# Stick-breaking attention: two exponentials in one buffer, one clamp, one product for both weights

## The diff under test

Buffers e0 (4) and e1 (2) become ee (4, each with both g), w0 and w1 become ww, t1 goes (the product is written over e1's half of ee). One clamp covers both halves and is done in place; adding 1 is an operation of its own behind it; both weights are one product, whose second operand reads ab twice through a broadcast dimension. Both exponentials wait for the weights of four units before.

```diff
...
-        e0 = [sb(es2, f"e0_{i}", [128, 2, 512], BF16) for i in range(4)]
-        e1 = [sb(es2, f"e1_{i}", [128, 2, 512], BF16) for i in range(2)]
+        ee = [sb(es2, f"ee{i}", [128, 2, 2, 512], BF16) for i in range(4)]
         fb = [sb(es2, f"fb{i}", [128, 2, 512], BF16) for i in range(2)]
-        t1 = [sb(es2, f"t1_{i}", [128, 2, 512], BF16) for i in range(3)]
         pp = [sb(es2, f"pp{i}", [128, 2, 512], BF16) for i in range(2)]
         lb = [sb(es2, f"lb{i}", [128, 2, 512], BF16) for i in range(2)]
         ab = [sb(es2, f"ab{i}", [128, 2, 512], BF16) for i in range(2)]
-        w0 = [sb(es2, f"w0_{i}", [128, 2, 512], BF16) for i in range(2)]
-        w1 = [sb(es2, f"w1_{i}", [128, 2, 512], BF16) for i in range(2)]
+        ww = [sb(es2, f"ww{i}", [128, 2, 2, 512], BF16) for i in range(2)]
 
         d_kv = [signal(f"d_kv{i}") for i in range(NKV)]
         d_ck = signal("d_ck")
...
         def pe_values(n):
             r, t = units[n]
             lo = first_column(n)
-            T.wait_ge(v_w.h, v_w.at((n, 1)))
+            T.wait_ge(v_w.h, v_w.at(n))
             if is_first(n) and r:
                 T.wait_ge(v_ot.h, v_ot.at(r - 1))
-            for g, w in ((0, w0), (1, w1)):
+            for g in range(2):
...
-                                       rhs=w[n % 2][:, h2, lo:512], start=is_first(n) and g == 0, stop=is_last(n) and g == 1,
+                                       rhs=ww[n % 2][:, g, h2, lo:512], start=is_first(n) and g == 0, stop=is_last(n) and g == 1,
...
         def act_scores(n, g):
             lo = first_column(n)
             A.wait_ge(p_z.h, p_z.at((n, g)))
-            if g == 0:
-                if n >= 4:
-                    A.wait_ge(v_w.h, v_w.at((n - 4, 0)))
-                dst = e0[n % 4]
-            else:
-                if n >= 2:
-                    A.wait_ge(v_t.h, v_t.at(n - 2))
-                dst = e1[n % 2]
-            A.activation(out=dst[:, :, lo:512], in_=ZZ[:, g, :, lo:512], func=AF.Exp).then_inc(a_e.h, a_e.up((n, g)))
+            if n >= 4:
+                A.wait_ge(v_w.h, v_w.at(n - 4))
+            A.activation(out=ee[n % 4][:, g, :, lo:512], in_=ZZ[:, g, :, lo:512], func=AF.Exp).then_inc(a_e.h, a_e.up((n, g)))
 
         def act_logs(n):
             lo = first_column(n)
...
             lo = first_column(n)
             A.wait_ge(p_tri.h, p_tri.at(n))
             if n >= 2:
-                A.wait_ge(v_w.h, v_w.at((n - 2, 1)))
+                A.wait_ge(v_w.h, v_w.at(n - 2))
             A.activation(out=ab[n % 2][:, :, lo:512], in_=XX[:, :, lo:512], func=AF.Exp).then_inc(a_x.h, a_x.up(n))
 
-        def dve_first(n):
+        def dve_pair(n):
+
             lo = first_column(n)
-            V.wait_ge(a_e.h, a_e.at((n, 0)))
-            V.tensor_scalar(out=fb[n % 2][:, :, lo:512], in0=e0[n % 4][:, :, lo:512], scalar1=CLAMP, scalar2=1.0,
-                            op0=ALU.min, op1=ALU.add).then_inc(v_f.h, v_f.up(n))
-
-        def dve_pair(n):
-            lo = first_column(n)
+            e = ee[n % 4]
             V.wait_ge(a_e.h, a_e.at((n, 1)))
-            V.tensor_scalar(out=e1[n % 2][:, :, lo:512], in0=e1[n % 2][:, :, lo:512], scalar1=CLAMP, scalar2=None,
+            V.tensor_scalar(out=e[:, :, :, lo:512], in0=e[:, :, :, lo:512], scalar1=CLAMP, scalar2=None,
                             op0=ALU.min).then_inc(v_c.h, v_c.up(n))
+            V.wait_ge(v_c.h, v_c.at(n))
+            V.tensor_scalar(out=fb[n % 2][:, :, lo:512], in0=e[:, 0, :, lo:512], scalar1=1.0, scalar2=None,
+                            op0=ALU.add).then_inc(v_f.h, v_f.up(n))
             V.wait_ge(v_f.h, v_f.at(n))
-            V.wait_ge(v_c.h, v_c.at(n))
-            V.tensor_tensor(out=t1[n % 3][:, :, lo:512], in0=fb[n % 2][:, :, lo:512], in1=e1[n % 2][:, :, lo:512],
+            V.tensor_tensor(out=e[:, 1, :, lo:512], in0=fb[n % 2][:, :, lo:512], in1=e[:, 1, :, lo:512],
                             op=ALU.mult).then_inc(v_t.h, v_t.up(n))
             if n >= 2:
                 V.wait_ge(a_l.h, a_l.at(n - 2))
             V.wait_ge(v_t.h, v_t.at(n))
-            V.tensor_tensor(out=pp[n % 2][:, :, lo:512], in0=t1[n % 3][:, :, lo:512], in1=e0[n % 4][:, :, lo:512],
+            V.tensor_tensor(out=pp[n % 2][:, :, lo:512], in0=e[:, 1, :, lo:512], in1=e[:, 0, :, lo:512],
                             op=ALU.add).then_inc(v_p.h, v_p.up(n))
 
         def dve_weights(n):
...
             V.wait_ge(a_x.h, a_x.at(n))
             if n >= 2:
                 V.wait_ge(p_o.h, p_o.at(n - 2))
-            V.tensor_tensor(out=w0[n % 2][:, :, lo:512], in0=e0[n % 4][:, :, lo:512], in1=ab[n % 2][:, :, lo:512],
-                            op=ALU.mult).then_inc(v_w.h, v_w.up((n, 0)))
-            V.tensor_tensor(out=w1[n % 2][:, :, lo:512], in0=t1[n % 3][:, :, lo:512], in1=ab[n % 2][:, :, lo:512],
-                            op=ALU.mult).then_inc(v_w.h, v_w.up((n, 1)))
+            stick = ab[n % 2][:, :, lo:512].unsqueeze(1).broadcast_to([128, 2, 2, 512 - lo])
+            V.tensor_tensor(out=ww[n % 2][:, :, :, lo:512], in0=ee[n % 4][:, :, :, lo:512], in1=stick, op=ALU.mult).then_inc(
+                v_w.h, v_w.up(n))
 
         def dve_output(n):
             r, t = units[n]
...
         def dve_attention():
             for n in range(NU + 4):
                 if n < NU:
-                    dve_first(n)
                     dve_pair(n)
                 if 0 <= n - 2 < NU:
                     dve_weights(n - 2)
```

More of the change, by code:

```diff
@@ L967, in pe_values @@
                                 v = (vnew[:, s, g, h * 64:(h + 1) * 64] if t == 4 else cvb[:, s, t, g, h * 64:(h + 1) * 64])
-                                ins = T.matmul(OB[h2 * 64:h2 * 64 + 64, q0:q0 + 64], lhsT=v, rhs=w[n % 2][:, h2, q0:q0 + 64],
+                                ins = T.matmul(OB[h2 * 64:h2 * 64 + 64, q0:q0 + 64], lhsT=v, rhs=ww[n % 2][:, g, h2, q0:q0 + 64],
                                                start=t == 4 and g == 0 and q0 == 0, stop=t == 0 and g == 1,
```

## What the kernel has to compute

```python
def _sb_block(q, k, v, q_pos, k_pos):
    z = jnp.einsum("bqhd,bkhd->bhqk", q, k).astype(jnp.float32) * (HEAD_DIM ** -0.5)
    causal = k_pos[None, :] < q_pos[:, None]
    log_keep = jnp.where(causal, jax.nn.log_sigmoid(-z), 0.0)
    rev = lax.cumsum(log_keep, axis=3, reverse=True)
    after = jnp.concatenate([rev[..., 1:], jnp.zeros_like(rev[..., :1])], axis=-1)
    w = jnp.where(causal, jnp.exp(jax.nn.log_sigmoid(z) + after), 0.0)
    return jnp.einsum("bhqk,bkhd->bqhd", w.astype(v.dtype), v)
```

## Where the time went without the edit

| what | value |
|---|---|
| time, median of 3 runs | 2717.16 us (2670.15 to 2741.02) |
| profiled execution, its own time | 2670.44 us |
| its span, slowest core | 2669.1 us |
| busy over the span: PE, DVE, ACT, POOL | 77%, 71%, 66%, 17% |
| 1300 to 1500 us, in the attention: busy ACT, DVE, PE | 190.75, 176.25, 139.49 of 200 us |
| granted TensorE clock in that stretch | 0.95 |

### Profiler output for the unedited kernel

The page is one execution under the profiler, slowest core; times in us unless marked ns, Lnnn a source line. Parts: engine busy times, 40 slices in busy tenths (PEclk is TensorE's granted clock), DMA queues, the critical chain, the costliest instruction groups (busy, mean ns, idle before and its releaser), DMA issues.

```text
span 2669.1 us, 41675 instructions; the slowest of 8 cores (2657.5 to 2669.1 us)
## 1 busy us (share of the span) xinstructions
PE 2051.5 (77%) x11298; PEld 847.5 (32%) x11298; DVE 1885.4 (71%) x3100; ACT 1756.0 (66%) x2445; POOL 458.6 (17%) x432
## 2 busy tenths in 40 slices
PE   3788888887267677677776767766999699999993
PEld 1334444344122222122221212212444244444441
DVE  1499999998468888988889898896444703343456
ACT  2477877777478999999999999996223542111132
POOL 4143333433400000000000000000110023333321
PEclk8898999988678998999999999898999999999996
DMA  9423333221361111111111111121732522232126
GB/s 179 122 68 111 119 119 95 92 87 56 43 117 44 40 42 43 36 41 40 37 40 37 40 36 41 40 85 48 99 36 74 172 64 32 40 56 33 32 64 189
DMA packets 133761, 185.99 MB, mean 70 GB/s; under 512 B 56608, under 2 KB 91424, under 8 KB 131488
## 3 DMA queue, kind: packets, MB, share of 16 engines
q1 hardware_dynamic: 85936, 148.46, 18.7%
q0 software_dynamic: 47600, 34.87, 9.3%
HBM read 169.91 MB, written 48.26 MB: 82 GB/s over the span
## 4 chain that ended last, share of the span: by engine, by line
PE 38%; ACT 21%; DVE 16%; issue 16%; DMA 6%; POOL 1%; ACTq 1%; DVEq 1%; another core or an unknown queue 0%; SPq 0%; POOLq 0%
ACT sb_e L991 11%; PE big L1356 8%; PE big L1369 8%; PE big L1207 5%; DVE sb_uc L563 3%; PE big L352 3%; PE big L407 3%; ACT sb_lb L999 3%; DMA y_own<-sb_xty 3%; ACT sb_ab L1007 2%; PE big L920 2%; DVE sb_t L1022 2%; DMA sb_W<-w_in 2%; DVE sb_rr L659 1%; DVE sb_w L1037 1%
## 5 line engine op out<-in xcount | busy, mean ns | idle before, releaser
L991 ACT ACTIVATE sb_e<-big 128x1024 bf16<-128x1024 f32 (+3 forms) x650 | 618.0, 1102 | 80.3 <-PE big L925 72.3
L999 ACT ACTIVATE sb_lb<-sb_pp 128x1024 bf16<-128x1024 bf16 (+3 forms) x325 | 367.9, 1132 | 0.3 <-DVE sb_pp L1027 0.3
L1435 DVE TENSOR_TENSOR sb_facc<-sb_facc,big 128x512 f32<-128x512 f32 x238 | 162.0, 687 | 290.5 <-PE big L1369 290.2
L1007 ACT ACTIVATE sb_ab<-big 128x1024 bf16<-128x1024 f32 (+3 forms) x325 | 355.4, 1094 | 14.2 <-PE big L936 5.9
L920 PE MATMUL big<-sb_QT_all,sb_kv 64*128 64x512 bf16 (+3 forms) x1280 | 249.8, 383 | 126.7 <-ACT sb_e L991 80.3
L1393 ACT ACTIVATE sb_rl<-big 128x512 f32<-128x512 f32 (+1 forms) x160 | 85.0, 533 | 329.4 <-PE big L1356 320.1
L352 PE MATMUL big<-sb_xn,sb_W 128*128 128x512 bf16 (+1 forms) x1040 | 237.6, 386 | 19.6 <-DMA sb_W<-w_in 19.6
L975 PE MATMUL po<-sb_w,sb_kv 128*64 128x512 bf16 (+3 forms) x1280 | 188.9, 373 | 82.1 <-DVE sb_OT_all L1051 40.6
L936 PE MATMUL big<-sb_lb,sb_ntri 128*128 128x512 bf16 (+3 forms) x650 | 186.4, 371 | 83.0 <-ACT sb_lb L999 82.1
L1022 DVE TENSOR_TENSOR sb_t<-sb_fb,sb_e 128x1024 bf16<-128x1024 bf16 (+3 forms) x325 | 199.3, 613 | 37.1 <-DVE sb_e L1018 4.1
L948 PE MATMUL big<-sb_lb,sb_nutri 128*128 128x512 bf16 (+3 forms) x616 | 173.9, 367 | 66.5 <-ACT sb_ab L1007 66.3
(11 more groups left out here) (176 smaller groups left out, 3289.5 us busy)
## 6 DMA issues: line engine op xcount, KB each, us to landing
sb_kv<-KV_d SPq DMA_DIRECT2D x160, 256.0 KB, 2.7
sb_xT<-xT SPq DMA_DIRECT2D x16, 2048.0 KB, 9.7
KV_d<-sb_kvc SPq DMA_DIRECT2D x32, 512.0 KB, 6.0
X_d<-sb_x1s SPq DMA_DIRECT2D x17, 512.0 KB, 2.9
sb_xty<-X_d SPq DMA_DIRECT2D x17, 512.0 KB, 4.3
sb_xt<-xown SPq DMA_DIRECT2D x16, 512.0 KB, 4.4
y_own<-sb_xty SPq DMA_DIRECT2D x16, 512.0 KB, 5.1
sb_W<-w_in POOLq DMA_DIRECT2D x40, 128.0 KB, 23.1
```

The lines of the kernel that those rows point to most:

```text
L991: A.activation(out=dst[:, :, lo:512], in_=ZZ[:, g, :, lo:512], func=AF.Exp).then_inc(a_e.h, a_e.up((n, g)))
L999: A.activation(out=lb[n % 2][:, :, lo:512], in_=pp[n % 2][:, :, lo:512], func=AF.Ln, bias=1.0).then_inc(a_l.h, a_l.up(n))
L1007: A.activation(out=ab[n % 2][:, :, lo:512], in_=XX[:, :, lo:512], func=AF.Exp).then_inc(a_x.h, a_x.up(n))
```

## Measured

Slower: a run takes 3.1% more time than it did.

The changed kernel took 2744.49 us (median; 2743.68 to 2876.05) against 2717.16 us (2670.15 to 2741.02). The ratio of comparable runs is 1.0309, 95% interval 1.0175 to 1.0443. The interval is wide, and the medians alone mislead, because executions differ by some per cent for reasons outside the kernel: three of the changed kernel lie at 2743.7 to 2744.5 us and two of the kernel before at 2670.2 us, 73.5 us apart (2.8%), while the profiled one took 2778.34 us. That the attention became longer is clear on every core: 1097.4 to 1099.6 us before, 1169.8 to 1175.1 us after.

A forecast was written before the change was run, and what follows sets the result against it. The prediction took VectorE to become the attention's limit, above ScalarE's 3.66 us round: 50 us at full width plus 15 to 20 us for narrow units and copies, some 65 to 70 us on 2670; predicted 2742 us, range 2700 to 2805.

The forecast's parts named there:

- ScalarE sets the pace today, VectorE has little room: In the attention from 1300 to 1500 us, ScalarE is busy 190.75 of 200 us, VectorE 176.25; full-width rounds begin every 3.66 us.
- The clamp of 2048 elements 0.70 us, the merged product 1.22 us: On VectorE at full width, durations estimated from 512 and 1024 elements: clamp 288 and 427 ns, weights 0.42 and 0.68 us.
- Merging the products saves only 0.07 us: On VectorE, the two weight products start 0.60 us apart today, so one product of about 1.22 us saves some 0.07 us.
- Three dependent steps with a gap of 0.11 us each, a round of 3.88 us: VectorE's chain of clamp, add, product, sum has three gaps instead of two; its full-width round becomes about 3.88 us.
- 0.22 us a round over 229 full-width units, 50 us: In the full-width attention, VectorE's 3.88 us round exceeds 3.66 by about 0.22 us; over 229 units this costs 50 us.
- 15 to 20 us for the narrow units and the output copies: Narrow units' first VectorE operation waits for both exponentials and copies of 17 outputs no longer hide: 15 to 20 us added.
- It ends within 2%: Other side: narrow units and ScalarE's waits absorb their part, merged operations run shorter; 0.1 us a round, about 2695 us; chance 0.34.

## Review

### Why the prediction was right

The main cause: one round of VectorE at full width became longer than one of ScalarE. It takes 3.87 us from clamp to clamp where ScalarE set 3.69 us before; with the two separate clamps put back alone it is 3.69 us again and the time is that of before (ratio 1.0004). In the 192 steady units (full width, from the ninth of a run on) of core 2 VectorE's operations, added up record by record, took only 22.7 us more than before; another 35.9 us came between them, as a third step that waits for its neighbour and as two overlaps fewer, of successive operations that do not depend on each other. Of these 58.6 us 24.0 took the place of VectorE's waits for ScalarE, and 34.6 are loss.

- **ScalarE sets the pace today, VectorE has little room.** Right. With 0.26 us taken out of the changed kernel's clamp alone, the steady units fell to 704.6 us, and with the separate clamps back to 705.6; they took 705.1 before. Two different savings on VectorE stop at the same pace, ScalarE's.
- **The clamp of 2048 elements 0.70 us, the merged product 1.22 us.** Right: 688 and 1219 ns. Both were worked out from the slope between two sizes.
- **Merging the products saves only 0.07 us.** Right: with the two products put back the median steady round is 3.93 instead of 3.87 us, and the attention rises from 1171.6 to 1191.8 us.
- **Three dependent steps with a gap of 0.11 us each, a round of 3.88 us.** Right: 24 us of gap over 229 units at each of the three, and 3.87 us.
- **0.22 us a round over 229 full-width units, 50 us.** Right in kind, a little too large: 42.5 us on core 2 (34.6 in 192 steady units, 6.5 in the next two of each run, 1.4 in the running streams). The pace before was read from the starts of ScalarE's exponentials, 3.66 us apart. VectorE waits for their ends, and these came 3.69 us apart, as VectorE's own rounds did (on core 2, from the 13th unit of a run on: starts 3.659, ends 3.687, VectorE's sums 3.687 us on average). So the excess was 0.18 us a round and not 0.22.
- **15 to 20 us for the narrow units and the output copies, because the first operation waits for both exponentials and the copies no longer hide.** Too small, 31.4 us on core 2, and for reasons that the runs do not bear out. The later start was not the cost: the kernel before with its first clamp waiting for both exponentials took a ratio of 1.0014, and its narrow units 267.7 us against 267.0. That the copies became exposed is not shown: VectorE stood still behind each copy before as well. Groups by line and shape of VectorE before, core 2, 700 to 1850 us, the clamp of the unit behind the copy (count, busy and mean, then idle time just before and what ended it):

```profile
L1018 DVE TENSOR_SCALAR sb_e<-sb_e 128x768 bf16<-128x768 bf16 x32 | 11.4, 357 | 29.9 <-ACT sb_e L991 29.9
```

After, this wait is 36.2 us, and with the later start alone it is 34.5 us, at almost no cost. On the rest of the narrow stretch VectorE worked nearly without a wait for others before, so a longer chain counts there almost in full. It is longer by what lies between the operations, for the operations themselves sum to 239.9 us before and 239.6 us after: in the 95 narrow units lost overlaps account for 15.3 us, gaps of dependent steps for 8.8 us and longer waits for ScalarE for 6.7 us. The prediction counted the third dependent step in the full-width round and gave it no price in the narrow units.
- **It ends within 2% if the operations run shorter than the slopes say or the waits absorb their part.** Neither happened: the merged operations took what the slopes said, and the wait behind the copies grew instead of shrinking.

The two errors, 50 for 42.5 and 15 to 20 for 31.4, were of opposite sign. The sum of 65 to 70 us on 2670, which gives 2735 to 2740, met an attention that is 73.9 us longer, and 2742 us met 2744.49. The mechanism was right; that the figure came so close was in part luck.

One more explanation was open after the first trace, that the weights in one product come later and hold up TensorE, which waited 302 us for them. The kernel with the two clamps back keeps that product, is as fast as the kernel before, and its TensorE waits 22.3 us there, so that wait was a result of VectorE's pace and not its cause.

### What to carry to other kernels

When two engines share a loop, add up each one's round from start to start, gaps of dependent steps included, and compare: here 0.18 us too much on the engine that was second cost more than 40 us of 2670. Merging two operations saves little (0.07 us a round for the products), but splitting a fused clamp-and-add to make a merge possible adds a whole pass and a dependent step, so count passes over the elements and dependencies, not instructions (325 fewer here, and slower). Read the other engine's pace from what it releases, that is from the ends of its operations. Treat stretches of small tiles by themselves, for the engine that paces them may be another than at full size.

### What the runs showed of the hardware beyond that

A dependent step cost about 0.18 us more on VectorE than an independent one: in the kernel after, a product of 0.69 us is followed by a sum that reads it 0.79 us after its start (1643.02 to 1643.81), and the sum, also 0.69 us, by a product that does not wait for it after 0.61 us (1643.81 to 1644.42). The Trainium skill, page "VectorE: DVE Perf Modes", section "The DRAIN you can't avoid", says that a semaphore after each of eight copies cost nothing against one after the last. Here every operation signals a semaphore, also the sum with the 0.61 us, and no run leaves the signals out; what cost was the wait for the neighbour's result. The advice of the Trainium skill on that page, section "Rules for kernel authors", not to fuse for speed but to keep the number of operations small, did not hold here by itself: a round of five operations took 3.87 us where six had taken 3.69 us, and another five, with the clamp and the addition fused again, 3.69 us with 0.20 us of waiting in it.

On an engine without idle time neither the duration of a record nor the distance of the starts was the pace. ScalarE's exponential of the running sum in the kernel before, timeline, slowest core:

```profile
1399.70 1.13 ACT L1007 ACTIVATE sb_ab<-big 128x1024 bf16<-128x1024 f32 x1
...
1403.36 1.16 ACT L1007 ACTIVATE sb_ab<-big 128x1024 bf16<-128x1024 f32 x1
...
1407.02 1.19 ACT L1007 ACTIVATE sb_ab<-big 128x1024 bf16<-128x1024 f32 x1
```

The starts are 3.66 us apart each time while the records grow by 0.03 us a round, and overlap the next one. The ends (1400.83, 1404.52, 1408.21) are 3.69 us apart, and that is the pace at which VectorE's rounds came. In the kernel after, where VectorE sets the pace, the same instruction shows 1.02 us, round after round:

```profile
1402.79 1.02 ACT L998 ACTIVATE sb_ab<-big 128x1024 bf16<-128x1024 f32 x1
...
1406.65 1.02 ACT L998 ACTIVATE sb_ab<-big 128x1024 bf16<-128x1024 f32 x1
```

So the mean of 1094 ns on the page of before against 928 after does not say that the exponential became cheaper: the longer records go with a faster pace, 3.69 against 3.87 us.
